# A PV product between the two score maps of an attention item, and the output copy between their biased minima

### What is the reference?

```python
for blk in range(S // Q_BLOCK):                      # 8 blocks of 128 queries
    q0 = blk * Q_BLOCK
    q1 = q0 + Q_BLOCK
    qb = q[:, q0:q1].astype(f32)
    kb = k[:, :q1].astype(f32)                       # block-causal: keys up to q1
    vb = v[:, :q1].astype(f32)
    s = jnp.einsum('bqhcd,bkhcd->bhcqk', qb, kb) * scale      # c = 0, 1: two score maps
    ...
    p = jax.nn.softmax(s + bias[None, :, None], axis=-1)
    w = p[:, :, 0] - lam * p[:, :, 1]
    outs.append(jnp.einsum('bhqk,bkhe->bqhe', w, vb))         # PV
```

### Which lines change?

TensorE's order in step t was map 0, map 1, head-output transposes (in three steps), PV product of t-4, weight transposes of t-2. It becomes map 0, head-output transposes, PV product of t-4, map 1, weight transposes of t-2. VectorE's order was minimum 0, minimum 1, output copy of t-5; it becomes minimum 0, output copy of t-5, minimum 1. The waits are the same ones; nothing is computed otherwise.

```diff
@@ VectorE
-                    for cc in range(2):
+                for cc in range(2):
+                    if t < NI:
                         dve.wait_ge(s_done, 2 * t + cc + 1)
                         ...
                                                accum_out=mx[:, row, cc:cc + 1]).then_inc(s_biased, 1)
-                u = t - 5
-                if 0 <= u < NI:
-                    dve.wait_ge(pv_done, u + 1)
-                    hh, i = item(u)
-                    if hh >= 2 and u % NB == 0:
-                        dve.wait_ge(t_done, tpos[("y", hh - 2)] + 1)
-                    V.tensor_copy(osb[:, hh % 2, i, :], ps[:, 6 + u % 2, 0:P]).then_inc(o_evac, 1)
+                    u = t - 5
+                    if cc == 0 and 0 <= u < NI:
+                        dve.wait_ge(pv_done, u + 1)
+                        if u // NB >= 2 and u % NB == 0:
+                            dve.wait_ge(t_done, tpos[("y", u // NB - 2)] + 1)
+                        V.tensor_copy(osb[:, u // NB % 2, item(u)[1], :], ps[:, 6 + u % 2, 0:P]).then_inc(o_evac, 1)
@@ TensorE
+            def scores(t, cc):
+                hh, i = item(t)
+                w = P * (i + 1)
+                if t >= 1:
+                    pe.wait_ge(s_biased, 2 * (t - 1) + cc + 1)
+                for s in range(0, w, HALF):
+                    for kx in (kh, kl):
+                        last = mm_(ps[:, 2 * cc + s // HALF, 0:min(HALF, w - s)], qs[hh % 2][:, cc, i * P:(i + 1) * P],
+                                   kx[hh % 2][:, cc, s:min(w, s + HALF)], start=(kx is kh), stop=(kx is kl))
+                last.then_inc(s_done, 1)
             for t in range(NI + 4):
                 if t < NI:
                     ...
-                    for cc in range(2):
-                        ...
-                        last.then_inc(s_done, 1)
+                    scores(t, 0)
                 if t in Y_STEPS:
                     transposed("y", Y_STEPS.index(t))
                 u = t - 4
                 ...
                     last.then_inc(pv_done, 1)
+                if t < NI:
+                    scores(t, 1)
```

More of the change, by code:

```diff
@@ L1488, in transposed @@
                 last.then_inc(t_done, 1)
+            def scores(t, cc):
[8 more added lines that the diff above has]
+                last.then_inc(s_done, 1)
             for t in range(NI + 4):
                 if t < NI:
-                    hh, i = item(t)
-                    w = P * (i + 1)
                     if t in (1, 2):
@@ L1497, in _ @@
                         pe.wait_ge(v_evac, NB - 2)
-                    pe.wait_ge(heads_loaded[hh % 2], 96 * (hh // 2 + 1))
-                    for cc in range(2):
[L1500 to L1505, removed]
-                        last.then_inc(s_done, 1)
+                    pe.wait_ge(heads_loaded[item(t)[0] % 2], 96 * (item(t)[0] // 2 + 1))
+                    scores(t, 0)
                 if t in Y_STEPS:
```

### Where does the old version spend its time?

One profiled execution on the slowest core, in us unless ns is written; L12 is line 12 of the kernel. 1 busy time (PEld: TensorE's weight loads), 2 busy tenths in 40 slices (PEclk: granted clock), 3 DMA queues, 4 the chain that ended last, 5 costly groups with the idle time before them and its releaser, 6 DMA issues.

```text
span 994.2 us, 13586 instructions
## 1 busy us (share of the span) xinstructions
PE 935.8 (94%) x4523; PEld 765.8 (77%) x4524; DVE 655.6 (66%) x883; ACT 507.1 (51%) x743; POOL 124.0 (12%) x163
## 2 busy tenths in 40 slices
PE   4999999999999887999999999999999999999983
PEld 4877767776888876888888788888888888888872
DVE  6655547887929998343248686868676767777650
ACT  7365556343238887332233455656464646566620
POOL 1000000111100110200000012222122212121211
PEclk9999999999999998999997999999999999999996
DMA  7211111448539900443255696969799796969712
GB/s 249 64 43 43 42 43 43 137 139 233 143 84 259 196 2 1 149 170 106 106 193 190 206 348 197 377 212 357 265 310 323 254 358 224 379 188 379 222 42 42
DMA packets 92293, 181.87 MB, mean 183 GB/s; under 512 B 13749, under 2 KB 34274, under 8 KB 92258
## 3 DMA queue, kind: packets, MB, share of 16 engines
q1 hardware_dynamic: 82498, 146.80, 44.1%
q0 software_dynamic: 9760, 34.61, 13.6%
HBM read 150.98 MB, written 30.41 MB: 182 GB/s over the span
## 4 chain that ended last, share of the span: by engine, by line
PE 83%; DVE 6%; ACT 6%; issue 3%; DMA 1%; SPq 0%; POOL 0%; DVEq 0%; ACTq 0%; POOLq 0%
PE ps L1641 40%; PE ps L1371 16%; PE ps L1470 9%; PE ps L1454 4%; PE ps L1611 2%; ACT pr L816 2%; PE ps L1548 1%; PE ps L1504 1%; DVE pr L1095 1%; PE ps L1407 1%; PE ps L1648 1%; PE ps L1487 1%; PE ps L1518 1%; DMA xs_a<-in_x 1%; ACT wT L782 1%
## 5 line engine op out<-in xcount | busy, mean ns | idle before, releaser
L1146 DVE TENSOR_TENSOR wlo<-raw,whi 128x1024 fp32r<-128x1024 f32 x192 | 225.1, 1219 | 45.7 <-ACT whi L862 26.5
L862 ACT ACTIVATE whi<-raw 128x1024 fp32r<-128x1024 f32 x192 | 197.7, 1058 | 74.9 <-PE ps L1641 74.9
L1641 PE MATMUL ps<-whi,xTh 128*128 128x512 f32 x384 | 153.6, 400 | 1.8 <-DVE xTl L1309 1.8
L1641 PE MATMUL ps<-whi,xTl 128*128 128x512 f32 x384 | 150.8, 393 | 0.0
L1641 PE MATMUL ps<-wlo,xTh 128*128 128x512 f32 x384 | 149.6, 389 | 0.0
L1371 PE MATMUL ps<-hnTh,wih 128*128 128x512 f32 x256 | 109.0, 426 | 0.0
L1371 PE MATMUL ps<-hnTl,wih 128*128 128x512 f32 x256 | 101.6, 397 | 0.0
L1371 PE MATMUL ps<-hnTh,wil 128*128 128x512 f32 x256 | 101.6, 397 | 0.0
L1641 PEld LDWEIGHTS ps<-whi,xTl 128*128 128x128 f32 x384 | 72.1, 188 | 17.0
L1641 PEld LDWEIGHTS ps<-whi,xTh 128*128 128x128 f32 x384 | 72.2, 188 | 16.4 <-issue 2.2
L1641 PEld LDWEIGHTS ps<-wlo,xTh 128*128 128x128 f32 x384 | 72.2, 188 | 15.2
(11 more groups left out here) (287 smaller groups left out, 1633.8 us busy)
## 6 DMA issues: line engine op xcount, KB each, us to landing
raw<-in_w_expert_gate SPq DMA_DIRECT2D x64, 512.0 KB, 6.0
raw<-in_w_expert_up SPq DMA_DIRECT2D x64, 512.0 KB, 6.2
raw<-in_w_expert_down SPq DMA_DIRECT2D x64, 512.0 KB, 8.3
wraw<-in_w_in SPq DMA_DIRECT2D x20, 512.0 KB, 4.6
qk_rows<-st_hi POOLq DMA_DIRECT2D x16, 256.0 KB, 2.4
qk_rows<-st_lo POOLq DMA_DIRECT2D x16, 256.0 KB, 3.2
qs<-qk_rows SPq DMA_DIRECT2D x8, 512.0 KB, 10.4
kh<-qk_rows SPq DMA_DIRECT2D x8, 512.0 KB, 12.4
```

Source lines behind the costliest of these rows:

```text
L862: A(whi[NC * j + c][:].rearrange("p k n -> p (k n)"), raw[:, j, c, :], ACT.Copy).then_inc(hi_ready[j], 1)
L1146: V.tensor_tensor(wlo[NC * j + c][:].rearrange("p k n -> p (k n)"), raw[:, j, c, :], whi[NC * j + c][:].rearrange("p k n -> p (k n)").bitc ...
L1641: last = mm_(ps[:, bank, :], lhs[a][:, n, :], rhs, start=(n == 0 and a == 0 and w is whi), stop=(n == (KD, KD, KE)[j] - 1 and a == 1))
```

### How fast was the old version?

| what | before |
|---|---|
| median of 3 runs | 995.81 us |
| profiled execution: time / span | 996.22 us / 994.2 us |
| granted TensorE clock, mean of the span | 0.982 |
| busy over the span: TensorE / VectorE / ScalarE | 935.8 / 655.6 / 507.1 us |
| from 300 to 375 us (attention): TensorE / VectorE / ScalarE | 67.29 / 70.67 / 62.01 of 75 us |

### What did the forecast say?

The prediction took VectorE, busy 23.40 of 25 us, to bound attention. Waits for second maps summed to 4 x 2.2 + 2 x 1.03 = 10.9 us; half was counted, +5 us, giving 1001 us, range 995 to 1008.

### What happened to the run time?

Change in run time: +0.89%.

The changed kernel takes 1004.59 us (median of 6 runs, 1002.34 to 1008.83) against 995.59 us of the kernel before beside it: a ratio of 1.0089, 95% interval [1.0065, 1.0113]. The profiled execution took 1002.34 us, its span is 1000.4 us, the mean granted clock 0.985.

What follows compares the result with a forecast made beforehand.

Steps and rivals of the forecast that it cites:

- the central +5 us: Whole kernel: half of the 10.9 us full sum of losses counted as added time, giving 1001 us.
- VectorE sets the pace, so every wait of it counts: Attention stage: VectorE, busy 23.40 of 25 us, sets the pace; at most 1.6 us per 25 to win.
- The wait by item, from the length of the product, the second map, the minimum and the copy: VectorE's second minimum: waits of 0.9 us at six blocks, about 0.8 at eight, some 0.5 at seven.
- Four heads with 2.2 us each: Attention: large-item losses counted in every head, 4 x 2.2 us of the full sum of 10.9 us.
- Half of the sum is given back by small items with slack: Small items after large ones: slack absorbs part of each loss, so half of 10.9 us counts, +5 us.
- Small items lose nothing, and TensorE's wait there is put to use: Items of few blocks: no loss; TensorE multiplies instead of waiting some tenths (0.24 us in the row) for the minimum.
- The output transposes of a finished head, also between the maps, cost 1.03 us in each of two heads: TensorE's queue: eight output transposes also land between the maps in two heads, adding 2 x 1.03 us.
- The strongest way to a slowdown: no slack in the loop, 1010 us: Loop through exponential, eviction, next transposes: all 10.9 us plus copy's delay add up, 1010 us; slower by over 1%: 0.24.
- the likeliest case: Whole kernel: 1001 us, with half of the 10.9 us lost; chance of within 1%: 0.71.

### Why was the prediction right on the wait and too low on its sum?

The forecast was 1001 us (range 995 to 1008), no change within 1% with a lean to slower; 1004.59 us came out, 0.89% more. The time lies in the range and the cause was named, but the central +5 us is little more than half of the +9.0. The main cause of the measured outcome is VectorE's wait for the second score map of items of five to eight key blocks, because TensorE works through a PV product before it makes that map: VectorE waited 17.4 us for maps instead of 7.3 us, and attention became 9.0 us longer. With TensorE's new order alone the kernel took 1.0103 of the time before; with VectorE's alone 1.0019; with the PV product between the maps only for large items 1.0102, only for small ones 1.0027; and with at most two blocks of the product (0.49 us) ahead of the second map of large items 1.0031. Large items have five to eight key blocks, small ones one to four.

- **VectorE sets the pace, so every wait of it counts.** Right in the main; the exceptions are the waits that came back, below. It was busy 23.40 of 25 us before and 21.26 after, with the same work. The Trainium skill ("Perfetto Trace Analysis", section "Identifying the Most-Contended Engine") says to judge VectorE by its occupancy and to optimize the engine with the highest; the trace agrees: this was the engine whose gaps became time, 9.0 of 10.6 us.
- **The wait by item, from the length of the product, the second map, the minimum and the copy.** Right in nearly each size. The six-block item was put at 0.9 us and waited 1.31, 1.08, 1.08 and 1.05; the eight-block item at 0.8 and 0.82; with the output transposes at 1.83 and 1.89 twice; the seven-block item at 0.5 and 0.46 and 0.48. That sum takes for granted that TensorE's matmuls aren't reordered, and the timelines show them starting in the order of the program. The Trainium skill ("PSUM — Partial Sum Buffer", section "Engine vs sequencer instructions") states that matmuls start and complete in program order; the trace agrees for the starts, the second map's first matmul starting at 329.30 behind a product begun at 327.60.
- **Four heads with 2.2 us each.** Slightly too much. The first head's eight- and seven-block items are steps 1 and 3, and the first PV product is in step 4, so 1.3 us of the 10.9 could never occur; the last head's seven-block item had no wait either. In return the first head's five-block item waited 0.55, which the sum had at nothing. These errors partly offset each other: all second-map waits of large items came to 10.6 us against 10.9 forecast, so the closeness of the totals is in part luck.
- **Half of the sum is given back by small items with slack.** This is the step that failed: the forecast took 5.9 of 10.9 us off, and of 10.6 us of waits 9.0 became run time. Where VectorE had no wait of its own behind the new one nothing came back: the delay against the kernel before stood at 4.10, 4.10 and 4.11 us at the second head's last two items and the next head's first. It came back in three places only, 2.6 us in all, where the kernel before had VectorE waiting anyway: 0.62 us behind the first head's six-block item, 0.66 and 0.22 us behind the third head's output transposes, 0.55 us behind the last head's. Against that stood about 1.0 us of small additions (waits of 0.22 to 0.23 us for the first map of eight blocks, and the copy). So the slack that counts is VectorE's own waits: 1.6 us of 25 were free, part of that gaps between its own dependent operations. That small items gave back by slack of the other engines was not seen.
- **Small items lose nothing, and TensorE's wait there is put to use.** Half right. TensorE's waits for VectorE's minima did fall, for matmuls and weight loads together from 5.1 to 3.0 us, but no run shows a gain from it. With the product moved for small items alone, attention lost 0.8 us more than from the copy alone, 0.5 of it at the two-block items. On top of the reordered large items, the small ones added 0.2 us.
- **The output transposes of a finished head, also between the maps, cost 1.03 us in each of two heads.** Right as a wait within the changed kernel (1.89 against 0.82), wrong as a cost of their own: moved alone they gave 0.9990 [0.9973, 1.0006]. VectorE waited 0.75 us for the second map, then no longer had its wait of 0.66 us at the next item, and ScalarE's earlier eviction of the transposes (338.94 against 339.68) took a wait of 0.22 us away behind that.
- **The strongest way to a slowdown: no slack in the loop, 1010 us.** Nearer to the truth in its size than the likeliest case: 9.0 us of the waits' 10.6 reached the end of attention. It did not hold that there is no slack, as 2.6 us came back. The copy's own part in it, a later second exponential and eviction, shows as 0.12 to 0.17 us at five places and 0.76 us in all with the copy moved alone; that kernel's remaining median difference, 1.4 us, lies behind the last item in the profiled execution and was not traced to a cause.

The clock has no part in the longer attention: from 300 to 375 us the granted clock is 1.00, the 2.4 GHz level, in both kernels, and from 375 to 400 us, where it falls below that for a part of the time, its mean is 0.86 in both. The time of a whole execution does differ with the mean granted clock: the changed kernel took 1002.34 us at 0.985 and 1008.83 at 0.974.

### What carries over to other kernels?

Before putting independent work between two products that feed the same saturated consumer, compare two lengths for each size of item: what stands ahead of the second product plus the product itself, against what the consumer does in the meantime. Where the first is longer, the consumer waits the difference, and if it is over 90% busy most of that is run time (here 9.0 of 10.6 us). Don't discount it for slack of other engines; look in the trace of the kernel before for waits that the consumer itself has right behind, for only where it had such waits did anything come back. Cut the inserted work to what fits (here two blocks of a product, 0.49 us, caused no wait where eight, 1.95 us, caused 1.08), and check which items have the inserted work at all before multiplying.
